# Products of constants at the starts of stages, sinks loaded first, a later table load, and a gate pass on ScalarE

## The diff under test

A helper, `keep_busy`, multiplies constants (the mask table) into a PSUM bank; nothing reads the result. TensorE runs it at the start of ten stage functions, ahead of the first wait, again in the experts after the first turn of tokens, and twice in the tail of attention. The sinks' load goes ahead of a weight load. In `stage_into_stream` the table of the square root is loaded after the second split instead of before the first. In the gates the pass min(a + b, 0) becomes max(-(a + b), 0) on ScalarE for three of four units, the sign of the logarithm is turned for all of them, and the exponentials take the opposite scale.

```diff
+def keep_busy(core, n, bank=7):
+    for _ in range(n):
+        core.nc.tensor.matmul(core.psum[:, bank, 0:2 * P], core.mask(M_ID),
+                              core.masks[:, M_ID:M_ID + 2, :].rearrange("p m t -> p (m t)"), start=True, stop=True)
 # first line of TensorE's program in each stage:
+            keep_busy(core, 4)      # mix: first projection
+            keep_busy(core, 3)      # gates
+            keep_busy(core, 5)      # into_stream (used three times)
+            keep_busy(core, 5)      # ffn_up
+            keep_busy(core, 2)      # att_in
+            keep_busy(core, 2)      # rwkv prepare (used four times)
+            keep_busy(core, 7)      # merge
+            keep_busy(core, 6)      # experts
...
             turn_x((None, 0))
+            keep_busy(core, 6)
             periods(pe, period)
 # attention, TensorE
                 turn(u)
+                if u >= NU - 2:
+                    pe.wait_ge(s_added, NU)
+                    keep_busy(core, 6 if u == NU - 2 else 3, 0)
 # attention, loads
+            sp.dma_start(sink[:], dram["attn_sink_2"].to_broadcast([P, AH])).then_inc(sink_in, 16)
             sp.dma_start(core.w_low[0][:], weight_columns(dram["w_in_2"][0], 12 * P, P)
                          ).then_inc(w_in, 16)
             sp.wait_ge(w_in, 16)
-            sp.dma_start(sink[:], dram["attn_sink_2"].to_broadcast([P, AH])).then_inc(sink_in, 16)
 # into_stream, ScalarE
-            nc.scalar.preload_act_table(ACT.Sqrt)
-
             def split(q):
...
                 high_part(nc, l_split[:, q % 2, 0], lhs(k, g)).then_inc(high, 1)
+                if q == 1:
+                    nc.scalar.preload_act_table(ACT.Sqrt)
 # gates, TensorE
-                    pe.wait_ge(a_min, u - 1)
+                    pe.wait_ge(*((first_min, 1) if u == 2 else (a_min, u - 2)))
 # gates, ScalarE
                 nc.scalar.activation(soft[j][:], lowered(u), ACT.Abs, bias=gate_bias(u)).then_inc(a_abs, 1)
+                if u == 0:
+                    act.wait_ge(negated, 4)
+                else:
+                    if u >= 2:
+                        act.wait_ge(sum_done, u - 1)
+                    nc.scalar.activation(g[j][:], lowered(u), ACT.Relu, bias=minus_bias[:, u:u + 1], scale=-1.0
+                                         ).then_inc(a_min, 1)
...
-                nc.scalar.activation(e_in[j][:], b[j][:], ACT.Exp, scale=1.0 / TAU).then_inc(e_done, 1)
+                nc.scalar.activation(e_in[j][:], b[j][:], ACT.Exp, scale=-1.0 / TAU).then_inc(e_done, 1)
...
-                nc.scalar.activation(e_out[j][:], b[j][:], ACT.Exp, scale=-1.0 / TAU).then_inc(ei_done, 1)
+                nc.scalar.activation(e_out[j][:], b[j][:], ACT.Exp, scale=1.0 / TAU).then_inc(ei_done, 1)
 # gates, VectorE
+            for u in range(4):
+                nc.vector.tensor_scalar(minus_bias[:, u:u + 1], gate_bias(u), -1.0, None, ALU.mult).then_inc(negated, 1)
...
-                dve.wait_ge(a_abs, u + 1)
-                if u >= 2:
-                    dve.wait_ge(sum_done, u - 1)
-                nc.vector.tensor_scalar(g[j][:], lowered(u), gate_bias(u), 0.0, ALU.add, ALU.min).then_inc(a_min, 1)
+                if u == 0:
+                    dve.wait_ge(a_abs, 1)
+                    nc.vector.tensor_scalar(g[0][:], lowered(0), gate_bias(0), 0.0, ALU.add, ALU.min
+                                            ).then_inc(first_min, 1)
                 dve.wait_ge(soft_done, u + 1)
-                dve.wait_ge(a_min, u + 1)
-                nc.vector.tensor_tensor(g[j][:], g[j][:], soft[j][:], ALU.subtract).then_inc(order, 1)
+                dve.wait_ge(*((first_min, 1) if u == 0 else (a_min, u)))
+                nc.vector.tensor_tensor(g[j][:], soft[j][:], g[j][:], ALU.subtract if u == 0 else ALU.add
+                                        ).then_inc(order, 1)
```

More of the change, by code:

```diff
@@ L781, in stage_gates @@
     soft, g, b = slots("gate_soft", 191, 59), slots("gate_log", 196, 64), slots("gate_sum", 201, 69)
+    minus_bias = core.at("gate_bias_negated", 74, [P, 4])
     reset = core.at("chunk_reset", 36, [P, N + 1])
@@ L787, in stage_gates @@
                           "e_done", "ei_done", "q_done", "k_done")
+        negated, first_min = s.sems("negated", "first_min")
         @s.b.gpsimd
```

## The computation

```python
# first block: the log decays of the gated linear attention
def gate_logdecay(a_low, w, b):
    a = (a_low @ w + b).astype(jnp.float32)
    return (jax.nn.log_sigmoid(a) / GLA_TAU).reshape(...)
# ... b = cumsum(g) in chunks of 64; q * exp(b), k * exp(-b)
x = x + gt1 * rmsnorm(yx @ w_out[i], g_post_mix[i])
x = x + gt2 * rmsnorm(conv_ffn(hx, ...), g_post_ffn[i])      # up, convolution, down
# second block
u = h @ w_in[layer]                                          # attention and RWKV projections
y_rwkv = rwkv7_bidir(u_rwkv, ...)
y_attn = banded_gqa_attention(q, k, v, attn_sink[layer])
#   m = max(max(s), sink); p = exp(s - m); denom = sum(p) + exp(sink - m)
merged = (sigmoid(gl_rwkv) * (y_rwkv @ w_proj_rwkv) + sigmoid(gl_attn) * (y_attn @ w_proj_attn))
x = x + merged @ w_out[layer]
x = x + expert_choice_moe(rms_norm(x, norm_ffn_g[layer]), w_router, w_gate, w_up, w_down)
return rms_norm(x, norm_final_g)
```

## The kernel as it stood

| | before |
|---|---|
| median of 3 runs, us | 3601.65 (3601.41 to 3604.25) |
| profiled execution, us | 3609.76, span 3608.0 |
| mean granted clock of TensorE | 0.920 |
| TensorE matmul busy | 3106.3 us, 86% |
| VectorE busy | 2077.2 us, 58% |
| ScalarE busy | 1325.4 us, 37% |
| GpSimd busy | 332.4 us, 9% |

### One profiled run, no edit

The page is one execution under the profiler, slowest core; times in us unless marked ns, Lnnn a source line. Parts: engine busy times, 40 slices in busy tenths (PEclk is TensorE's granted clock), DMA queues, the critical chain, the costliest instruction groups (busy, mean ns, idle before and its releaser), DMA issues. The chain is left out here.

```text
span 3608.0 us, 57788 instructions
## 1 busy us (share of the span) xinstructions
PE 3106.3 (86%) x24483; PEld 2432.8 (67%) x24483; DVE 2077.2 (58%) x2583; ACT 1325.4 (37%) x1763; POOL 332.4 (9%) x231
## 2 busy tenths in 40 slices
PE   6899857699999899777988888867999966999995
PEld 2687655588888788554576665756666645888884
DVE  4443355566666343345567676676211357898985
ACT  2211233321111232346334342443200225777774
POOL 2000011100000000201020111110000000212210
PEclk8899888799999999899998989888999977999997
DMA  4442003211111332202002020101210346999996
GB/s 172 158 158 71 18 18 140 71 47 47 47 52 41 140 117 76 82 6 76 19 3 68 2 69 2 52 2 62 76 41 23 140 187 223 384 400 395 399 393 226
DMA packets 220245, 424.23 MB, mean 118 GB/s; under 512 B 13362, under 2 KB 122884, under 8 KB 219780
## 3 DMA queue, kind: packets, MB, share of 16 engines
q1 hardware_dynamic: 214418, 401.56, 31.0%
q0 software_dynamic: 4608, 16.78, 1.8%
q10 hardware_dynamic: 1013, 2.86, 0.2%
HBM read 387.62 MB, written 33.55 MB: 117 GB/s over the span
## 5 line engine op out<-in xcount | busy, mean ns | idle before, releaser
L213 DVE TENSOR_TENSOR w_exp_low<-w_exp,w_exp_high 128x2048 fp32r<-128x2048 f32 x192 | 438.1, 2291 | 56.4 <-ACT w_exp_high L208 56.2
L208 ACT ACTIVATE w_exp_high<-w_exp 128x2048 fp32r<-128x2048 f32 x192 | 368.0, 1920 | 125.9 <-PE psum L221 125.9
L219 PE MATMUL psum<-ffn_high,w_high 128*128 128x512 f32 x704 | 275.2, 391 | 7.5 <-DVE w_low L213 7.5
L220 PE MATMUL psum<-ffn_low,w_high 128*128 128x512 f32 x704 | 274.9, 390 | 0.0
L221 PE MATMUL psum<-ffn_high,w_low 128*128 128x512 f32 x704 | 274.8, 390 | 0.0
L1513 DVE SCALAR_TENSOR_TENSOR ffn_hidden<-u_padded,param_columns,ffn_hidden 128x1024 f32 (+1 forms) x176 | 226.0, 1284 | 21.1 <-DVE ffn_hidden L1509 1.6
L219 PE MATMUL psum<-w_exp_high,x_turned_high 128*128 128x512 f32 x512 | 203.8, 398 | 7.0 <-DVE w_exp_low L213 7.0
L221 PE MATMUL psum<-w_exp_high,x_turned_low 128*128 128x512 f32 x512 | 201.2, 393 | 0.0
L220 PE MATMUL psum<-w_exp_low,x_turned_high 128*128 128x512 f32 x512 | 201.0, 392 | 0.0
L2471 DVE COPY inverse<-psum 64x512 f32<-64x512 f32 x192 | 121.7, 637 | 75.0 <-PE psum L2306 50.0
L219 PEld LDWEIGHTS psum<-ffn_high,w_high 128*128 128x128 f32 x704 | 132.8, 189 | 35.6 <-DVE w_low L213 7.9
(11 more groups left out here) (518 smaller groups left out, 7587.1 us busy)
## 6 DMA issues: line engine op xcount, KB each, us to landing
w_exp<-in_exp_w_gate SPq DMA_DIRECT2D x32, 2048.0 KB, 12.0
w_exp<-in_exp_w_up SPq DMA_DIRECT2D x32, 2048.0 KB, 11.3
w_exp<-in_exp_w_down SPq DMA_DIRECT2D x32, 2048.0 KB, 13.1
w_raw<-in_w_up SPq DMA_DIRECT2D x44, 512.0 KB, 3.8
ffn_down_ring<-in_w_down SPq DMA_DIRECT2D x44, 512.0 KB, 3.4
ada_weights_late<-in_w_ada SPq DMA_DIRECT2D x16, 1024.0 KB, 6.2
mix_out_ring<-in_w_out SPq DMA_DIRECT2D x32, 512.0 KB, 3.8
mixers_hT<-hidden SPq DMA_DIRECT2D x4, 4096.0 KB, 13.9
```

The lines of the kernel that those rows point to most:

```text
L208: return nc.scalar.activation(out, src, ACT.Copy, scale=scale)
L213: return nc.vector.tensor_tensor(out, src, high.bitcast(F32), ALU.subtract)
L219: nc.tensor.matmul(out, left[0], right[0], start=start, stop=False)
L220: nc.tensor.matmul(out, left[0], right[1], start=False, stop=False)
```

## On the chip

The edit hardly moved the run time (-0.46%).

| | before | after |
|---|---|---|
| median, us | 3602.23 (5 runs, 3601.41 to 3605.53) | 3585.06 (5 runs, 3584.13 to 3591.03) |
| ratio | 1 | 0.9954, 95% interval 0.9942 to 0.9965 |
| span of the profiled execution, us | 3608.0 | 3582.9 |
| mean granted clock | 0.920 | 0.929 |

The kernel became 17.2 us faster. That is inside the range forecast and 6 us above the time forecast, but it is the sum of terms that look unlike those forecast. The first reading is of the first output projection, which answers to the rows of it in the earlier trace rows. Timeline of the kernel after: start, us, engine, line, operation.

A forecast was written before the change was run, and what follows sets the result against it. TensorE was taken to bound the kernel at the starts of most product stages, idling, then working on a slow clock. Terms of 16.5, 2, 3.5 and 3 us made 25, discounted to 22: 3579 us, range 3566 to 3592.

The forecast's parts named there:

- attention's projection: Start of attention's input projection: constants fill idle time; about 3 us together with attention's tail and the four preparations.
- The discount of 3 us: Whole kernel: 25 us cut to 22, as the clock may start low again after the constants and a little lies off-path.
- the forecast's way to a slower kernel: Constants outlast idle time, clock rises no earlier: some 14 stages begin up to 1 us later, about 3610 us; slower, chance 0.03.
- Slow start made fast, 2 us in each of six stages: First projection, three output projections, up projection, experts: constants move slow-clock work into idle time, 2 us each.
- Merge, 1.5 us: Start of the merge: constants in TensorE's idle time shorten its slow-clock work, 1.5 us.
- Table load, 2 us in three stages: Moving the 1.28 us load behind the first splits gives about 0.7 us in each of three stages, 2 us.
- Gates, 3.5 us: Gates, limited by VectorE: three 1.54 us passes go to ScalarE, 4.6 us less on VectorE, some 3.5 us gained.
- Sinks first, 3 us: Attention: TensorE waited 6.9 us for the first addition, held by the sinks; loading them first gives about 3 us.

## Review

### Why the prediction was right in its time and wrong in its terms

**The main cause.** The kernel went from 3602.23 to 3585.06 us because TensorE works less on its lower clock nearly everywhere (511 us of the traced span at 0.50 instead of 577 us, although 37 of the 511 are new in attention's projection), and VectorE and a load keep it waiting less. Without the products of constants the changed kernel took 3594.98 us, so the other parts bring 9 us. With them, and with attention's projection freed of its loss, it took 3569.5 to 3570.4 us, so beside the other parts the constants could bring 25 us; alone on the kernel before they brought 17 us. Of the 25 us 16 were lost in one place: in attention's projection the granted clock fell to 0.50 for 41 us and the stage took 109.6 instead of 93.3 us, in both traces of the changed kernel. Leaving out just the two products of constants ahead of that stage gave 3569.53 us; keeping them and taking away the wait of 1.21 us ahead of the narrow products gave 3570.43 us. So the loss comes from that wait together with where it stands in time, which the constants moved: the slow start ended after 4.0 us of the stage instead of 6.5 us. Counted from the clock's rise, the last wide product ahead of the wait started at 62.5, 63.0, 63.3 and 63.8 us in traces that kept the clock, and at 64.3 and 64.5 us in the two that lost it; without the wait it started at 64.3 us too, and the clock stayed. Once down, the clock stayed down for 34 us of unbroken narrow products. Why the place in time decides is not shown.

**The step that failed: attention's projection.** The forecast put the starts of attention's projection and of four RWKV preparations and the tail of attention together at about 3 us of gain. It saw only the start of the stage, where the gain came (the rise 2.5 us earlier), and did not ask what a shift does to the stage's later wait. The traced loss is 16.3 us, five times that term and of the other sign. The discount of 3 us, partly for a clock that might start again from low in a gap after the constants, named the clock, but another place. The count was wrong as well: the preparation with constants runs once and not four times, and ten stages begin with constants, not some 14, so the forecast's way to a slower kernel was priced for four stages too many.

**What covered it.** The terms of the forecast add up to 25 us. Without the fall of the clock the change is worth 34.6 us by medians taken together (3604.08 us before, 3569.53 us), 9 to 10 us more. In the traces the RWKV stages went from 768.9 to 756.6 us, where a part of 3 us had been counted, and their time on the slow clock fell from 181.6 to 155.4 us. Only the first preparation among them has constants, and it gained nothing (57.6 and 57.7 us). The gain lies in the four longest RWKV stages, which have none: 535.5 and 534.5 us in the two traces without any constants, 524.3 to 528.1 us in the six with them. No term of the forecast stood for these 6 to 11 us, and their cause stays open, as no run took the two constants out there alone. So a loss of 16 us that was not foreseen met a gain of 9 to 10 us that was not foreseen either and a discount of 3 us. That the time came out 6 us from 3579 us is in good part luck, and no proof of the sum.

**Slow start made fast, 2 us in each of six stages.** Right for the up projection (2.9 us, 2.4 of it from the constants) and for one of the three output projections (the down projection is the second): these gave 3.2, 4.5 and 3.7 us with the table load, of which the constants account for 1.1, 1.1 and 2.6 us, so about half of the 2 us in two of them. Too low for the experts (3.4 us here, 2.1 us when the same kernel was traced again, and 5.1 to 5.3 us in the traces of four variants with the constants). Wrong for the first projection, with 0.3 us, although 10 us less of it was slow. The products behind the start wait for split weights, and TensorE, being done sooner with the first ones, waits longer. The first product of the stage and the one behind the next wait, before:

```profile
103.41 0.80 PE L219 MATMUL psum<-w_tm_split,mix_ctx_high 128*128 128x512 f32 x1 [6.60 <-DVE w_tm_split L213]
112.20 0.50 PE L219 MATMUL psum<-w_tm_split,mix_ctx_high 128*128 128x512 f32 x1 [0.20 <-DVE w_tm_split L213]
```

After:

```profile
102.88 0.50 PE L219 MATMUL psum<-w_tm_split,mix_ctx_high 128*128 128x512 f32 x1 [0.44 <-DVE w_tm_split L213]
112.71 0.80 PE L219 MATMUL psum<-w_tm_split,mix_ctx_high 128*128 128x512 f32 x1 [4.09 <-DVE w_tm_split L213]
```

The second wait grew from 0.20 to 4.09 us, and behind it the clock was low again (0.80 us for a product).

**Merge, 1.5 us.** Nothing: 296.5 us in every trace. The constants brought the clock up (1.00 at the first real product), but that product started 6.6 us into the stage before and after, and the first eight blocks of tokens are split by VectorE, one every 1.13 us, and TensorE takes them as they come, with 0.17 us of idle time at each from the second on. The timeline of TensorE after:

```profile
2516.94 0.50 PE L219 MATMUL psum<-mixers_high,w_gates_split 128*128 128x512 f32 x1 [0.81 <-DVE w_gates_split L213]
...
2518.08 0.50 PE L219 MATMUL psum<-mixers_high,w_gates_split 128*128 128x512 f32 x1 [0.17 <-DVE mixers_low L213]
...
2519.21 0.50 PE L219 MATMUL psum<-mixers_high,w_gates_split 128*128 128x512 f32 x1 [0.17 <-DVE mixers_low L213]
```

Three products took 1.28 us on the slow clock before (one start each 0.43 us), little more than VectorE needs for a block, so the slow clock cost nearly nothing there.

**Table load, 2 us in three stages.** Too low: against the constants alone, the traces in which the load was moved too have the three stages shorter by 4.1 to 5.6 us together. The load of 1.28 us stands behind the splits. With no constants the three output projections gave 2.1, 3.4 and 1.1 us against before, 6.6 us; with constants alone the first two gave 2.5 and 2.9 us and the third 0.8 us, and with both 3.2, 4.5 and 3.7 us. The two parts overlap in two stages and add to more in the third; why was not tried. The differences against before rest on its one trace. The Trainium skill, page ScalarE: Activation LUTs, section on what the load costs, states about 1283 ns; the trace agrees, 1.28 us. It adds a drain of about 1380 ns at each switch; here a split began right behind the load before the change (load from 566.79 us, split at 568.08 us), so this trace shows no time for one there.

**Gates, 3.5 us.** Right in size for the stage: 3.1 us without constants, and 3.6 us against the stage with the pass put back on VectorE (42.3 to 38.7 us). But the linear attention behind it took 2.0 to 2.5 us more than before in every variant (73.3 to 73.8 us against 71.3 us): the clock rose there 21 to 22 us into the stage, and for a while already after 5.7 us before. Gates and linear attention together took 115.8 us before, 115.1 us with the pass and no constants, 116.0 us with constants and no pass, and 112.4 us with both. By the one trace of before, each alone brought next to nothing there, and both together 3.4 us.

**Sinks first, 3 us.** Right in kind, a little low: the wait of 7.0 us for the sinks is gone, and attention was 4.2 us shorter (109.3 to 105.1 us) without any constants, and 0.3 us shorter with the constants alone.

### What to carry to other kernels

Products of constants ahead of a stage paid where TensorE's own issue rate set the pace of its first products (2.4 us in the up projection), and nothing where another engine fed them block by block (the merge). After any shift of a stage, look at the granted clock in every later window of narrow products, above all behind a short wait, and take the wait away (here by waiting only for the banks in use). Read the change stage by stage, since a loss of 16 us can hide in a total that looks as forecast, and set the traced execution against the median: here that of before was 7.5 us above it.

### What the runs showed of the hardware that was not expected

- A wait of only 1.21 us, ahead of products that multiply as many columns as their weight load takes, let the clock fall from 1.00 to 0.50 and keep it there for 41.0 us, until after the stage's end, with TensorE busy without a pause as long as the narrow products lasted. The same products without the wait, or with the wait 0.5 us or more earlier after the clock's rise, ran at 1.00 throughout. Once the clock was down, 34 us of products without a pause (34.00 of 34.00 us busy when the changed kernel was traced again) did not bring it back.
- The Trainium skill, page TensorE: Matmul & The Clock Gate, in its warm-up note, says that the ramp penalty is under 1% of a typical kernel span. What the constants gave back, 25 us of 3,600 us, is 0.7%, but that is only a part: 577 us of the 3608.0 us before were at 0.50, and 511 us after, much of it while TensorE waited; what that costs in all was not measured. The fall in mid-stage, 16 us, is a loss of another kind.
- The same note says that the ramp varies from run to run. Here the two traces of the changed kernel agree: the clock rose 4.0 and 3.8 us into attention's projection and fell 68.3 us after that rise in both, and the stage took 109.6 us in both.
